# Two transformer blocks on one core: token halves at the norms, next splits drawn forward

## The chip, the cores and the metric

One core of one Trainium2 chip. The metric is the device time of one execution in microseconds, lower is better. The engines are named as in the profile: PE (TensorE), ACT (ScalarE), DVE (VectorE), POOL (GpSimd), SP (the queue that issues the loads and stores); they run side by side and meet only at semaphores, and each takes its instructions in order.

## What is computed

x is 256 tokens by 2048 channels, all float32. Two blocks follow one another. Each is a mixer and a SwiGLU feed-forward, both with a residual; the second is modulated by a vector c. Cut to what matters here:

```
# block 1
x = x + hybrid_mixer_1(rms_norm(x) * g)             # projections, two kinds of attention, w_out
x = x + (silu(h @ w_gate) * (h @ w_up)) @ w_down    # h = rms_norm(x) * g
# block 2; sh, sc, g1, g2 from silu(c) @ ada_w + ada_b
h = rms_norm(x, mix_pre_g) * (1 + sc1) + sh1
y = attention and depthwise convolution of h @ w_in, @ w_out
x = x + g1 * rms_norm(y, mix_post_g)
h = rms_norm(x, ffn_pre_g) * (1 + sc2) + sh2
y = (silu(h @ w_gate) * (h @ w_up)) @ w_down
x = x + g2 * rms_norm(y, ffn_post_g)
```

## The kernel before, in words

**Products.** Every large product runs in chunks of 512 output columns (CW). The 256 tokens are two tiles of 128 (TT = 2, called tile 0 and tile 1, or token halves). A chunk walks over the contraction in units of two blocks of 128 (KPU = 2): 8 units for a width of 2048, and 8, 8 or 6 for the groups of w_down. To keep float32 accuracy each operand is split into a high part and the rest: `w_hi` and `w_lo` for a weight unit, `act_hi`/`act_lo` or `mid_hi`/`mid_lo` for the activations. A unit is twelve products of 128 x 128 by 128 x 512 (lines 918, 919, 924): high by high, low by high and high by low, for two blocks and two tiles. Both tiles' accumulators (`acc(C)`, two PSUM banks; the next chunk uses the other two) are filled side by side.

**Weights.** SP loads a unit of raw weights (512 KB, line 619) into one of four raw slots as soon as the low split of the unit four before is done. ACT copies it to `w_hi` (line 1292), DVE subtracts to get `w_lo` (line 1676). There are four split slots: ACT and DVE wait before unit U until PE has finished unit U - 4 (semaphore `parts_used`, counted once per unit). In a chunk's unit 3 ACT and DVE take up the accumulators of the chunk before (`pre`): for w_down a sum into `x_res` or `y_acc`, with squares on ACT where a norm follows. DVE also forms the modulation rows between its splits (`ada_step`, line 1653); PE sums them over partitions at unit 5 (lines 940, 943), DVE keeps the result (`ada_keep`).

**Norms.** Three norms stand where nothing can be prepared in advance, since they need the whole product before them:
- norm A, after the first feed-forward (statistic 2): `last_add` takes the last accumulators into `x_res`, ACT squares them with a row sum (line 1095), DVE reduces (`mean_root`, line 1433), ACT takes the root, DVE the reciprocal (line 1435).
- norm B, after the second output projection (statistics 3 and 4): the same for y, with a gate product in place of the sum, then `gated_add` (x += y * rstd, eight pieces of 512 columns, line 1769), then squares of all of x (eight more, in turn with the pieces), and a second root.
- the tail (statistic 5), after the last chunk: sum, squares, gate products (line 1573), root, the eight pieces of `gated_add`, and four stores of 512 KB (line 672).

**The head chunk** behind norms A and B (`S_IN2[0]`, `S_FFN2[0]`) makes its own activations unit by unit: ACT and DVE scale the rows of tile 0 and 1 by rstd (`rows`, lines 1115 and 1443, into one of two `ysb` slots), PE turns them (`turn_rows`, line 825, four transposes), DVE multiplies by scale and adds shift (line 1458, `zsb`), ACT writes the high part (`norm_hi`, line 1123), DVE the low part (`low`, line 1532), and PE multiplies. The order of each engine's work is written out by hand in the two functions called `first_split`. Before the change ACT's turn for unit u is: rows of u+1, high part of u-1, w_hi of u. DVE's turn is: rows of u+1, modulate u, w_lo of u, low part of u. PE turns the rows of unit u+2 after the products of unit u, and begins unit u once its low part is there.

Of the kernel before, what the change touches and what calls it, by code (L numbers as in the profile page):

```python
# [14 lines left out]
def build_two_blocks(nc, io, out):  # L15
# [239 lines left out]
    LAST_U = {"in1": U_CMP, "out2": S_OUT2[-1]["U"] + NU, "in2": S_IN2[-1]["U"] + NU}  # L255
# [47 lines left out]
    with top:  # L303
# [4 lines left out]
        def sem(name):  # L308
            return top.enter_context(nc.semaphore(name))
# [181 lines left out]
        x_updated, out_stored = sem("x_updated"), sem("out_stored")  # L491
# [56 lines left out]

        def squares(i):

            return i * TT * (D // CW) - (D // CW if i else 0)
# [13 lines left out]
        def _(sp):  # L565
# [103 lines left out]
            for t in range(TT):  # L669
                for h in range(2):  # L670
                    sp.wait_ge(x_updated, 4 * (TT + t) + 2 * h + 2)
                    sp.dma_start(out[0, t * P:(t + 1) * P, h * D // 2:(h + 1) * D // 2],
                                 x_res[:, t, h * D // 2:(h + 1) * D // 2]).then_inc(out_stored, 16)
            sp.wait_ge(out_stored, 16 * 2 * TT)
# [82 lines left out]
        def _(pe):  # L757
# [134 lines left out]

            def gemm(c, r, before=lambda u: None, after=lambda u: None):
                hi, lo = (act_hi, act_lo) if c["st"] == "act" else (mid_hi, mid_lo)
                C, nu = c["C"], c["nu"]
                A_ = acc(C)
                for u in range(nu):
# [13 lines left out]
                    U = c["U"] + u  # L911
                    s = U % SPLIT_SLOTS
                    pe.wait_ge(hi_done, at(U + 1, r, 2 * nu))
                    for kk in range(KPU):
                        k = KPU * u + kk
                        for t in range(TT):
                            h_, l_ = hi[:, k, t * P:(t + 1) * P], lo[:, k, t * P:(t + 1) * P]
                            pe.matmul(A_[t][:, :], h_, w_hi[:, s, kk, :], start=(k == 0), stop=False)  # L918
                            pe.matmul(A_[t][:, :], l_, w_hi[:, s, kk, :], start=False, stop=False)  # L919
                    pe.wait_ge(lo_done, at(U + 1, r, 2 * nu))  # L920
                    for kk in range(KPU):
                        k = KPU * u + kk
                        for t in range(TT):
                            ins = pe.matmul(A_[t][:, :], hi[:, k, t * P:(t + 1) * P], w_lo[:, s, kk, :], start=False,  # L924
                                            stop=(k == KPU * nu - 1))
                    ins.then_inc(parts_used, 1)
# [156 lines left out]
        def _(act):  # L1083
# [7 lines left out]
            n_sq = [0]  # L1091

            def square(i, t, q, src):

                act.activation(ysb[:, 0, :], src, ACT.Square, accum_out=sq_sum[:, i, t, q:q + 1]).then_inc(ss_act, 1)  # L1095
                n_sq[0] += 1
                act.wait_ge(ss_act, n_sq[0])
# [19 lines left out]

            def first_split(c, n, i_stat):
# [251 lines left out]
            pre(LAST_FFN1, LAST_C["ffn1"], None)  # L1370
# [35 lines left out]
            act.wait_ge(parts_used, LAST_U["out2"])  # L1406
            pre(LAST_OUT2, LAST_C["out2"], None)
# [9 lines left out]
            pre(LAST_FFN2, LAST_C["ffn2"], None)  # L1417
            root(5)
# [3 lines left out]
        def _(dve):  # L1422
# [7 lines left out]
            def mean_root(i):  # L1430

                dve.wait_ge(ss_act, squares(i + 1))
                dve.tensor_reduce(mean_sq[:, i, :], sq_sum[:, i, :, :], AX.X, ALU.add).then_inc(ms_ready, 1)
# [12 lines left out]
            def first_split(c, n, i_stat):  # L1446

                def before(u):
                    i = n * NU + u
                    if u + 1 < NU:  # L1450
                        rows(i + 1, i_stat)
# [10 lines left out]
                def after(u):  # L1462
                    low(n * NU + u, u)

                rows(n * NU, i_stat)
                split(c, None, before, after)
# [69 lines left out]
            def pre(prev, C, r):  # L1536
# [17 lines left out]
                if kind == "add":  # L1554
# [3 lines left out]
                    for t in range(TT):  # L1558
                        o = d[:, t, cols_n]
                        if how == "gated_copy":  # L1560
                            dve.wait_ge(ss_act, squares(i) + TT * n + t + 1)
# [7 lines left out]
                    if how == "gated_sum":  # L1569
                        for t in range(TT):  # L1570
                            dve.wait_ge(ss_act, squares(i) + TT * n + t + 1)
# [192 lines left out]
            def gated_add(i_stat, base):  # L1764

                for t in range(TT):
                    for q in range(D // CW):
                        cols_q = slice(q * CW, (q + 1) * CW)
                        dve.scalar_tensor_tensor(x_res[:, t, cols_q], y_acc[:, t, cols_q], rstd[:, i_stat, t:t + 1],
# [167 lines left out]
```

## Time and profile before

| | us |
|---|---|
| median of three runs (2327.63 to 2329.49) | 2328.12 |
| the profiled execution | 2329.24 |
| its span | 2327.4 |
| PE busy | 2261.6 |
| DVE busy | 1520.7 |
| ACT busy | 1090.1 |

The span is the time from the first to the last record of the profile; the execution's own time is 1.8 us longer. Busy time counts the matmuls as modelled by the profiler, which overlap one another, so a start-to-start distance says more of PE's pace than a duration does. An "idle before" in brackets is the time that the engine stood still ahead of the row, with the instruction that released it.

### The profile page before, as it was taken

Reading aid. Unit: us, or ns where it says so; the run is one execution under the profiler, and the core shown is the slowest. Engines: PE = TensorE matmul, PEld = TensorE weight load, DVE = VectorE, ACT = ScalarE, POOL = GpSimd, SP = SyncE. Lnnn points to the kernel's source line nnn. Section 1 sums busy time; section 2 is a strip of 40 time slices with the busy share of each in tenths; the row PEclk is TensorE's granted clock in tenths of the full one; section 3 lists DMA queues with packets and bytes.
Section 4 is the critical chain, followed back from the end, with each engine's and each line's share of the span. In section 5 each row is a group of like instructions: output and inputs, shape, how many; then the busy total and the mean of one; then the engine's idle time right before and its main releaser. Section 6 shows DMA issues by size and latency. Waiting matters only on the chain.

```text
span 2327.4 us, 29351 instructions
## 1 busy us (share of the span) xinstructions
PE 2261.6 (97%) x10344; PEld 1870.2 (80%) x10344; DVE 1520.7 (65%) x1971; ACT 1090.1 (47%) x1520; POOL 163.8 (7%) x178
## 2 busy tenths in 40 slices
PE   8999999999999999999989999989999999999997
PEld 6888777888888888888878887767888888888886
DVE  5445467767777777777766886867777544554555
ACT  5565354544434444334445775645443344444443
POOL 4000000000000000000000885000000000000000
PEclk9999999999999999999999999999999999999999
DMA  7556507778888888888766664666887666666663
GB/s 218 179 177 195 151 32 265 239 250 281 276 284 280 280 278 276 286 282 275 262 208 199 191 184 123 234 218 205 280 282 257 191 191 189 192 191 191 191 181 135
DMA packets 274359, 511.79 MB, mean 220 GB/s; under 512 B 20055, under 2 KB 28933, under 8 KB 273980
## 3 DMA queue, kind: packets, MB, share of 16 engines
q1 hardware_dynamic: 270108, 509.94, 69.0%
q8 instruction: 71, 1.16, 0.2%
q10 hardware_dynamic: 4128, 0.26, 0.1%
q14 instruction: 52, 0.43, 0.1%
HBM read 508.04 MB, written 2.10 MB: 219 GB/s over the span
## 4 chain that ended last, share of the span: by engine, by line
PE 93%; DVE 3%; issue 2%; ACT 1%; DMA 1%; SPq 0%; DVEq 0%; ACTq 0%
PE bank L918 29%; PE bank L919 29%; PE bank L924 29%; PE bank L876 1%; PE bank L953 1%; PE bank L1020 1%; PE bank L940 1%; PE bank L890 1%; DVE w_lo L1676 0%; PE bank L825 0%; ACT w_hi L1292 0%; ACT ysb L1095 0%; PE bank L982 0%; PE bank L970 0%; DVE ada_acc L1653 0%
## 5 line engine op out<-in xcount | busy, mean ns | idle before, releaser
L1676 DVE TENSOR_TENSOR w_lo<-raw,w_hi 128x1024 fp32r<-128x1024 f32 x760 | 936.4, 1235 | 601.4 <-ACT w_hi L1292 593.2
L1292 ACT ACTIVATE w_hi<-raw 128x1024 fp32r<-128x1024 f32 x760 | 803.7, 1061 | 971.7 <-PE bank L924 913.0
L918 PE MATMUL bank<-w_hi,act_hi 128*128 128x512 f32 x2080 | 821.0, 395 | 7.4 <-issue 4.0
L919 PE MATMUL bank<-w_hi,act_lo 128*128 128x512 f32 x2080 | 813.7, 391 | 0.0
L924 PE MATMUL bank<-w_lo,act_hi 128*128 128x512 f32 x2080 | 558.2, 390 | 0.0
L918 PEld LDWEIGHTS bank<-w_hi,act_hi 128*128 128x128 f32 x2080 | 392.5, 189 | 89.8 <-issue 5.5
L924 PEld LDWEIGHTS bank<-w_lo,act_hi 128*128 128x128 f32 x2080 | 392.3, 189 | 82.6
L919 PEld LDWEIGHTS bank<-w_hi,act_lo 128*128 128x128 f32 x2080 | 392.6, 189 | 80.4 <-issue 0.7
L918 PE MATMUL bank<-w_hi,mid_hi 128*128 128x512 f32 x960 | 377.7, 393 | 5.1 <-DVE mid_lo L1608 3.1
L919 PE MATMUL bank<-w_hi,mid_lo 128*128 128x512 f32 x960 | 373.9, 389 | 0.0
L1653 DVE SCALAR_TENSOR_TENSOR ada_acc<-ada_raw,c_act,ada_acc 128x512 f32<-128x512 f32 x360 | 269.7, 749 | 7.7 <-DMA ada_raw<-in_ada_w 0.4
L924 PE MATMUL bank<-w_lo,mid_hi 128*128 128x512 f32 x960 | 256.8, 389 | 0.0
L918 PEld LDWEIGHTS bank<-w_hi,mid_hi 128*128 128x128 f32 x960 | 180.2, 188 | 44.8 <-DVE mid_lo L1608 3.6
L919 PEld LDWEIGHTS bank<-w_hi,mid_lo 128*128 128x128 f32 x960 | 180.3, 188 | 38.0 <-issue 1.2
L924 PEld LDWEIGHTS bank<-w_lo,mid_hi 128*128 128x128 f32 x960 | 180.2, 188 | 37.8
L750 POOL TENSOR_TENSOR convT<-convT,ada_raw 128x256 f32<-128x256 f32 x120 | 131.1, 1115 | 22.9 <-ACT ada_raw L1281 19.0
L742 POOL TENSOR_SCALAR convT<-uT,conv_w_cols,cols 128x256 f32<-128x256 f32 x4 | 3.2, 796 | 911.4 <-DVE uT L1614 911.4
L1281 ACT ACTIVATE ada_raw<-uT,conv_w_cols 128x256 f32<-128x256 f32 x120 | 53.5, 497 | 0.0
L1608 DVE TENSOR_TENSOR mid_lo<-bank,mid_hi 128x512 f32 (+1 forms) x44 | 28.3, 686 | 37.5 <-ACT mid_hi L1265 37.5
L1633 DVE SCALAR_TENSOR_TENSOR bank<-uT,conv_w_cols,bank 128x256 f32<-128x256 f32 x116 | 51.4, 480 | 0.5
L1265 ACT ACTIVATE mid_hi<-bank 128x512 f32 (+1 forms) x44 | 24.0, 597 | 52.5 <-PE bank L876 52.5
L1323 ACT ACTIVATE prob<-cost,row_min 128x128 f32<-128x128 f32 x64 | 28.7, 450 | 40.0 <-DVE row_min L1741 36.3
(246 smaller groups left out, 929.8 us busy)
## 6 DMA issues: line engine op xcount, KB each, us to landing
ada_raw<-in_ada_w SPq DMA_DIRECT2D x192, 512.0 KB, 5.2
raw<-in_w_gate SPq DMA_DIRECT2D x176, 512.0 KB, 4.4
raw<-in_w_up SPq DMA_DIRECT2D x176, 512.0 KB, 4.5
raw<-in_w_down SPq DMA_DIRECT2D x176, 512.0 KB, 4.2
raw<-in_w_in SPq DMA_DIRECT2D x168, 512.0 KB, 3.7
raw<-in_w_out SPq DMA_DIRECT2D x64, 512.0 KB, 5.4
raw<-in_cmp_w_k SPq DMA_DIRECT2D x4, 512.0 KB, 4.4
raw<-in_cmp_w_v SPq DMA_DIRECT2D x4, 512.0 KB, 4.4
```

The lines of the kernel that those rows point to most:

```text
L750: pool.tensor_tensor(convT[:, g, :], convT[:, g, :], conv_tmp[:, n % N_TMP, :], ALU.add).then_inc(conv_pool, 1)
L918: pe.matmul(A_[t][:, :], h_, w_hi[:, s, kk, :], start=(k == 0), stop=False)
L919: pe.matmul(A_[t][:, :], l_, w_hi[:, s, kk, :], start=False, stop=False)
L924: ins = pe.matmul(A_[t][:, :], hi[:, k, t * P:(t + 1) * P], w_lo[:, s, kk, :], start=False, stop=(k == KPU * nu - 1))
L1265: act.activation(mid_hi[:, bass.ds(k0, 4), t * P:(t + 1) * P], TURN[t][:, :].rearrange("p (k t) -> p k t", t=P), ACT.Copy).then_inc(mid_hi ...
L1281: act.activation(conv_tmp[:, n % N_TMP, :], uT[:, g, k:k + T], ACT.Copy, scale=conv_w_cols[:, g, k:k + 1]).then_inc(conv_prod, 1)
L1292: act.activation(w_hi[:, U % SPLIT_SLOTS].rearrange("p k n -> p (k n)"), raw[:, R % RAW_SLOTS].rearrange("p k n -> p (k n)"), ACT.Copy).th ...
L1323: act.activation(prob[:, i % 2, c0:c0 + n], cost[:, i % 2, c0:c0 + n], ACT.Exp, bias=row_min[:, i % 2, t:t + 1], scale=-1.0, accum_out=row ...
L1608: dve.tensor_tensor(mid_lo[:, bass.ds(k0, 4), t * P:(t + 1) * P], TURN[t][:, :].rearrange("p (k t) -> p k t", t=P), mid_hi[:, bass.ds(k0, ...
L1633: ins = dve.scalar_tensor_tensor(o, src, wk, part, ALU.mult, ALU.add)
L1653: ins = dve.scalar_tensor_tensor(ada_acc[:, :], w, cc, ada_acc[:, :], ALU.mult, ALU.add)
L1676: dve.tensor_tensor(w_lo[:, U % SPLIT_SLOTS].rearrange("p k n -> p (k n)"), raw[:, R % RAW_SLOTS].rearrange("p k n -> p (k n)"), w_hi[:, U ...
```

## The change

- **Token halves.** In the last chunk before norm A and before norm B the last unit is done for tile 0 first, with a signal of its own (`half_done`), then for tile 1. In the very last chunk the last four units are done so. The adds and squares of the two tiles wait and run separately (`last_add`, `last_square`). In the tail tile 0's whole chain (square, root, reciprocal, gated sum) goes ahead of tile 1's.
- **Splits ahead.** Before the last add of norms A and B, ACT and DVE split the first three units of the head chunk (`EARLY_HEAD = 3`); inside the head chunk they split unit u+3 in the turn of unit u.
- **Order in the head chunk.** ACT's turn for unit u: w_hi of u+3, rows of u+2, high part of u. DVE's: rows of u+2, modulate u+1, low part of u, w_lo of u+3. PE's products of a unit: high by w_hi (needs the high part), high by w_lo, low by w_hi (needs the low part).
- **Pieces.** The gated sum and squares of norm B go in four pieces of 1024 columns in place of eight of 512. In the tail tile 0 takes two pieces of 1024, tile 1 one of 1024 and two of 512, each stored when done: five stores.
- The column modulation of the last block and the scale and shift of the head move behind the last adds of norm A, ahead of its reduction; the gate row of norm B is kept before the third early split.

The diff, cut to its core ("..." marks what is left out):

```diff
+    TAIL = S_FFN2[-1]
+    BY_TILE = {S_FFN1[-1]["C"]: 1, S_OUT2[-1]["C"]: 2, TAIL["C"]: 3}
+    HEADS = (S_IN2[0]["C"], S_FFN2[0]["C"])
+    EARLY_HEAD = 3
...
@@ sync
-            for t in range(TT):
-                for h in range(2):
-                    sp.wait_ge(x_updated, 4 * (TT + t) + 2 * h + 2)
-                    sp.dma_start(out[0, t * P:(t + 1) * P, h * D // 2:(h + 1) * D // 2], ...
+            for h in range(2):
+                sp.wait_ge(x_out, h + 1)
+                sp.dma_start(out[0, 0:P, h * D // 2:(h + 1) * D // 2], ...
+            for n, (c0, c1) in enumerate(((0, 1024), (1024, 1536), (1536, D))):
+                sp.wait_ge(x_out, 3 + n)
+                sp.dma_start(out[0, P:T, c0:c1], x_res[:, 1, c0:c1]).then_inc(out_stored, 16)
...
@@ tensor
-                gemm(c, None, lambda u: pe.wait_ge(act_lo_done, n * NU + u + 1), after)
+                gemm(c, None, lambda u: pe.wait_ge(act_hi_done, n * NU + u + 1), after)
...
+            def products(c, r, u, tiles):
...
+                pe.wait_ge(hi_done, at(U + 1, r, 2 * nu))
+                if n is not None:
+                    part(hi, w_hi)
+                    pe.wait_ge(lo_done, U + 1)
+                    part(hi, w_lo)
+                    pe.wait_ge(act_lo_done, n * NU + u + 1)
+                    return part(lo, w_hi, stop=True)
...
+                by_tile = {TAIL["C"]: SPLIT_SLOTS}.get(C, 1) if C in BY_TILE else 0
...
+                    if u < nu - by_tile:
+                        products(c, r, u, range(TT)).then_inc(parts_used, 1)
+                    elif u == nu - by_tile:
+                        for uu in range(u, nu):
+                            ins = products(c, None, uu, [0])
+                        ins.then_inc(half_done, 1)
+                        for uu in range(u, nu):
+                            products(c, None, uu, [1]).then_inc(parts_used, 1)
...
@@ scalar
+            def last_square(prev, C, t):
...
             def first_split(c, n, i_stat):
...
-                def before(u):
-                    if u + 1 < NU:
-                        rows(n * NU + u + 1, i_stat)
-                    if u >= 1:
-                        norm_hi(u - 1)
-
                 rows(n * NU, i_stat)
-                split(c, None, before)
-                norm_hi(NU - 1)
+                rows(n * NU + 1, i_stat)
+                for u in range(NU):
+                    if u + EARLY_HEAD < NU:
+                        split(c, None, units=[u + EARLY_HEAD])
+                    if u + 2 < NU:
+                        rows(n * NU + u + 2, i_stat)
+                    norm_hi(u)
...
             root_table()
-            pre(LAST_FFN1, LAST_C["ffn1"], None)
+            split(S_IN2[0], None, units=range(EARLY_HEAD))
+            for t in range(TT):
+                last_square(LAST_FFN1, LAST_C["ffn1"], t)
             root(2)
...
             for t in range(TT):
-                for q in range(D // CW):
-                    act.wait_ge(x_updated, 4 * t + q + 1)
-                    square(4, t, q, x_res[:, t, q * CW:(q + 1) * CW])
+                for q in range(2):
+                    act.wait_ge(x_new, 2 * t + q + 1)
+                    square(4, t, q, x_res[:, t, q * D // 2:(q + 1) * D // 2])
...
@@ vector, first_split
+                rows(n * NU, i_stat)
+                rows(n * NU + 1, i_stat)
+                modulate(0)
+                for u in range(NU):
+                    if u + 2 < NU:
+                        rows(n * NU + u + 2, i_stat)
+                    if u + 1 < NU:
+                        modulate(u + 1)
                     low(n * NU + u, u)
+                    if u + EARLY_HEAD < NU:
+                        split(c, None, units=[u + EARLY_HEAD])
...
-            last_add(LAST_FFN1, LAST_C["ffn1"], S_FFN1[-1]["U"] + S_FFN1[-1]["nu"], KEEP_FFN1)
-            mean_root(2)
-
+            split(S_IN2[0], None, units=range(EARLY_HEAD))
+            for t in range(TT):
+                last_add(LAST_FFN1, LAST_C["ffn1"], t)
+            ada_keep(KEEP_FFN1, None)
...
+            mean_root(2)
             first_split(S_IN2[0], 2, 2)
...
-            last_add(LAST_OUT2, LAST_C["out2"], LAST_U["out2"], KEEP_OUT2)
+            split(S_FFN2[0], None, units=range(EARLY_HEAD - 1))
+            ada_keep(KEEP_OUT2, None)
+            dve.wait_ge(ada_out, KEEP_OUT2["blk"] + 1)
+            split(S_FFN2[0], None, units=[EARLY_HEAD - 1])
+            for t in range(TT):
+                last_add(LAST_OUT2, LAST_C["out2"], t)
             mean_root(3)
-            gated_add(3, 0)
+            gated_add()
...
-            mean_root(5)
-            dve.wait_ge(y_gated, TT * (D // CW))
-            gated_add(5, TT * (D // CW))
+            q3 = slice(D - CW, D)
+            for t in range(TT):
+                last_add(LAST_FFN2, LAST_C["ffn2"], t)
+                dve.wait_ge(ss_act, SQ_AT[5, t, 3])
+                dve.tensor_tensor(y_acc[:, t, q3], y_acc[:, t, q3], gate_row2[:, q3], ALU.mult).then_inc(y_gated, 1)
+                dve.tensor_reduce(mean_sq[:, 5, t:t + 1], sq_sum[:, 5, t, :], AX.X, ALU.add).then_inc(ms_end, 1)
...
```

## Rows read from the trace of the kernel before

**Rows 1.** The page, part 1: busy time of PE.

```profile
PE 2261.6 (97%) x10344; PEld 1870.2 (80%) x10344; DVE 1520.7 (65%) x1971; ACT 1090.1 (47%) x1520; POOL 163.8 (7%) x178
```

**Rows 2.** Timeline of PE, norm A: start us, us, engine, line, op.

```profile
1206.06 1.94 PE L825 MATMUL bank<-ident,ysb 128*128 128x128 f32 x8 [5.12 <-DVE ysb L1443]
1210.02 0.77 PE L918 MATMUL bank<-w_hi,act_hi 128*128 128x512 f32 x1 [2.02 <-issue]
...
1214.83 0.60 PE L825 MATMUL bank<-ident,ysb 128*128 128x128 f32 x4
...
1217.12 1.08 PE L924 MATMUL bank<-w_lo,act_hi 128*128 128x512 f32 x4
1218.03 0.60 PE L825 MATMUL bank<-ident,ysb 128*128 128x128 f32 x4
```

**Rows 3.** Timeline of ACT, norm A and head chunk.

```profile
1204.99 0.91 ACT L1115 ACTIVATE ysb<-x_res,rstd 128x256 f32<-128x256 f32 x2 [0.23 <-DVE rstd L1435]
...
1208.76 1.04 ACT L1292 ACTIVATE w_hi<-raw 128x1024 fp32r<-128x1024 f32 x1
1209.70 0.49 ACT L1115 ACTIVATE ysb<-x_res,rstd 128x256 f32<-128x256 f32 x1
...
1216.50 0.64 ACT L1123 ACTIVATE act_hi<-zsb 128x512 fp32r<-128x512 f32 x1 [0.46 <-DVE zsb L1458]
```

**Rows 4.** Timeline of DVE, norm A and head chunk.

```profile
1196.66 3.17 DVE L1653 SCALAR_TENSOR_TENSOR ada_acc<-ada_raw,c_act,ada_acc 128x512 f32<-128x512 f32 x4
...
1201.24 1.29 DVE L1566 TENSOR_TENSOR x_res<-bank,x_res 128x512 f32<-128x512 f32 x2
1204.21 0.16 DVE L1433 TENSOR_REDUCE mean_sq<-sq_sum 128x2 f32<-128x8 f32 x1 [1.68 <-ACT ysb L1095]
...
1207.19 0.99 DVE L1458 TENSOR_SCALAR zsb<-bank,norm_scale,norm_shift 128x256 f32<-128x256 f32 x2 [1.01 <-PE bank L825]
...
1234.13 3.50 DVE L1676 TENSOR_TENSOR w_lo<-raw,w_hi 128x1024 fp32r<-128x1024 f32 x3
```

**Rows 5.** Timelines of PE, ACT and DVE, norm B.

```profile
1558.60 1.07 PE L924 MATMUL bank<-w_lo,mid_hi 128*128 128x512 f32 x4
1570.98 1.97 PE L825 MATMUL bank<-ident,ysb 128*128 128x128 f32 x8 [11.31 <-ACT ysb L1115]
...
1559.77 0.60 ACT L1095 ACTIVATE ysb<-bank 128x512 f32<-128x512 f32 x1 [9.21 <-PE bank L924]
...
1560.56 1.34 DVE L1562 TENSOR_TENSOR y_acc<-bank,gate_row 128x512 f32<-128x512 f32 x2 [0.16 <-ACT ysb L1095]
...
1562.72 5.39 DVE L1769 SCALAR_TENSOR_TENSOR x_res<-y_acc,rstd,x_res 128x512 f32<-128x512 f32 x8
1569.63 0.16 DVE L1433 TENSOR_REDUCE mean_sq<-sq_sum 128x2 f32<-128x8 f32 x1 [1.52 <-ACT ysb L1095]
```

**Rows 6.** Timelines of PE and DVE in the tail, and the stores' time to landing.

```profile
2313.09 1.07 PE L924 MATMUL bank<-w_lo,mid_hi 128*128 128x512 f32 x4
2314.19 1.29 DVE L1566 TENSOR_TENSOR y_acc<-bank,y_acc 128x512 f32<-128x512 f32 x2 [7.74 <-PE bank L924]
...
2316.33 1.45 DVE L1573 TENSOR_TENSOR y_acc<-y_acc,gate_row 128x512 f32<-128x512 f32 x2 [0.85 <-ACT ysb L1095]
2317.70 0.15 DVE L1433 TENSOR_REDUCE mean_sq<-sq_sum 128x2 f32<-128x8 f32 x1
...
2318.48 5.39 DVE L1769 SCALAR_TENSOR_TENSOR x_res<-y_acc,rstd,x_res 128x512 f32<-128x512 f32 x8
...
DMA to landing us min/median/max: 3.0/3.1/3.3
```

**Rows 7.** Busy times by stretch (PE, PEld, DVE, ACT, POOL; PEclk, DMA, GB/s); an attention row.

```profile
1210.00:1212.00 2.00, 1.98 (x5) 1.61 (x6) 2.00 (x4) 1.08 (x3) 0.00 (x0) 0.50 0.68 188
...
1450.00:1455.00 5.00, 2.64 (x15) 1.85 (x14) 4.92 (x17) 2.85 (x7) 0.00 (x0) 1.00 0.01 3
...
1453.17 0.55 PE L970 MATMUL bank<-ident,prob 128*128 128x128 f32 x3 [1.85 <-DVE prob L1755]
```

More of the change, by code:

```diff
@@ L891, in consume, with part @@
                 ins.then_inc(turned, 1)
+            def products(c, r, u, tiles):
+                hi, lo = (act_hi, act_lo) if c["st"] == "act" else (mid_hi, mid_lo)
+                A_, nu, U = acc(c["C"]), c["nu"], c["U"] + u
+                s = U % SPLIT_SLOTS
+                n = HEADS.index(c["C"]) + 2 if c["C"] in HEADS else None
+                def part(a, w, stop=False):
+                    for kk in range(KPU):
+                        k = KPU * u + kk
+                        for t in tiles:
+                            ins = pe.matmul(A_[t][:, :], a[:, k, t * P:(t + 1) * P], w[:, s, kk, :],
+                                            start=(k == 0 and a is hi and w is w_hi),
+                                            stop=(stop and k == KPU * nu - 1))
+                    return ins
+                pe.wait_ge(hi_done, at(U + 1, r, 2 * nu))
[5 more added lines that the diff above has]
+                    return part(lo, w_hi, stop=True)
+                for kk in range(KPU):
+                    k = KPU * u + kk
+                    for t in tiles:
+                        h_, l_ = hi[:, k, t * P:(t + 1) * P], lo[:, k, t * P:(t + 1) * P]
+                        pe.matmul(A_[t][:, :], h_, w_hi[:, s, kk, :], start=(k == 0), stop=False)
+                        pe.matmul(A_[t][:, :], l_, w_hi[:, s, kk, :], start=False, stop=False)
+                pe.wait_ge(lo_done, at(U + 1, r, 2 * nu))
+                return part(hi, w_lo, stop=True)
             def gemm(c, r, before=lambda u: None, after=lambda u: None):
-                hi, lo = (act_hi, act_lo) if c["st"] == "act" else (mid_hi, mid_lo)
                 C, nu = c["C"], c["nu"]
-                A_ = acc(C)
+                by_tile = {TAIL["C"]: SPLIT_SLOTS}.get(C, 1) if C in BY_TILE else 0
                 for u in range(nu):
@@ L910, in gemm @@
                     before(u)
[L911 to L926, printed above, removed]
+                    if u < nu - by_tile:
[6 more added lines that the diff above has]
+                            products(c, None, uu, [1]).then_inc(parts_used, 1)
                     after(u)
@@ L1416, in _ @@
             root_table()
-            pre(LAST_FFN2, LAST_C["ffn2"], None)
-            root(5)
+            for t in range(TT):
+                last_square(LAST_FFN2, LAST_C["ffn2"], t)
+                act.wait_ge(ms_end, t + 1)
+                act.activation(std[:, 5, t:t + 1], mean_sq[:, 5, t:t + 1], ACT.Sqrt, bias=consts[:, 0:1],
+                               scale=1.0 / D).then_inc(std_end, 1)
         @block.vector
@@ L1430, in mean_root @@
             def mean_root(i):
-                dve.wait_ge(ss_act, squares(i + 1))
-                dve.tensor_reduce(mean_sq[:, i, :], sq_sum[:, i, :, :], AX.X, ALU.add).then_inc(ms_ready, 1)
+                n = 2 if i == 4 else D // CW
+                dve.wait_ge(ss_act, SQ_AT[i, 0 if i == 0 else TT - 1, n - 1])
+                dve.tensor_reduce(mean_sq[:, i, :], sq_sum[:, i, :, 0:n], AX.X, ALU.add).then_inc(ms_ready, 1)
                 dve.wait_ge(std_ready, i + 1)
@@ L1446, in first_split, with modulate @@
             def first_split(c, n, i_stat):
-                def before(u):
+                def modulate(u):
                     i = n * NU + u
-                    if u + 1 < NU:
-                        rows(i + 1, i_stat)
                     dve.wait_ge(xn_turned, i + 1)
@@ new lines, in gated_add, with gated_out @@
+            def gated_add():
+                for t in range(TT):
+                    for h in range(2):
+                        cols_h = slice(h * D // 2, (h + 1) * D // 2)
+                        dve.scalar_tensor_tensor(x_res[:, t, cols_h], y_acc[:, t, cols_h], rstd[:, 3, t:t + 1],
+                                                 x_res[:, t, cols_h], ALU.mult, ALU.add).then_inc(x_new, 1)
+                dve.wait_ge(x_new, 2 * TT)
+            def gated_out(t, c0, c1):
+                dve.scalar_tensor_tensor(x_res[:, t, c0:c1], y_acc[:, t, c0:c1], rstd[:, 5, t:t + 1],
+                                         x_res[:, t, c0:c1], ALU.mult, ALU.add).then_inc(x_out, 1)
```

103 lines of the change are left out of this document (71 added, 32 removed).

## The prediction

> **What bounds the kernel now.** The page comes first: PE is busy for 2261.6 of 2327.4 us [rows 1], so a change can only gain where PE stands idle, and loses wherever PE is made to wait. The timeline of PE alone then shows where it stands idle around the three norms touched: from 1200.94 to 1206.06 and again until the first product at 1210.02 (norm A, between the first feed-forward and the second input projection) [rows 2]; from 1559.67 to 1570.98 (norm B, between the second output projection and the second feed-forward) [rows 5]; and from 2314.16 to the end of the span at 2327.4 (the tail) [rows 6]. The timelines of DVE and ACT in the same stretches give the chain that fills each gap: add the last accumulator, square, reduce, square root, reciprocal, scale the rows, turn them, modulate, split high and low. In the head chunk behind the norm PE then runs from unit to unit with no wait: 3.20 us each [rows 2], which is twelve products of 0.227 us (four in 0.91), four transposes and the restart behind them. That last reading matters most, since this head has nothing to gain and can only be disturbed.
>
> **The tail, by token half.** The last four units of the last chunk do tile 0 first, so tile 0 is complete 24 products, 5.44 us, before 2314.16, at 2308.72. The products are as many as before and two running into one bank already follow each other at 0.227 us, so the order costs PE nothing; the splits of the last unit are now due 4.1 us after the pass over tile 0 begins near 2303.2, while ACT and DVE together need about 2 x 0.94 + 1.22 = 3.1 us for the last two units from there. If that cover failed PE would lose 1 us or so.
> DVE's chain for one tile: add 0.65, 0.85 to the gate product (the square on ACT is in it), gate 0.70, and 0.78 from the reduction to the first sum [rows 6]. A sum of 512 columns takes 5.39/8 = 0.67; one of 1024 lies between 1.14 (w_lo, 1024 wide, back to back [rows 4]) and 1.35 (two of 512). I take 1.20, nearer to w_lo, which has the same width and two wide inputs too. Tile 0: 2308.75 + 0.65 + 0.85 + 0.70 + 0.78 + 2 x 1.20 = 2314.13, just free for tile 1 at 2314.19. Tile 1: 2314.19 + 2.98 = 2317.17, then 1.20 + 0.67 + 0.75 = 2319.8. Before, the last sum ended at 2323.87: 4.1 us gained. The last store shrinks from 512 to 256 KB. Four of 512 KB left 1.35 us apart and each landed in 3.0 to 3.3 us [rows 6], so half the size is worth 0 to 0.68 us; I take 0.4, since part of those 3.1 us cannot be transfer. **Tail: -4.5** (-3.9 to -4.9). The Trainium skill ("DMA: Bandwidth & Descriptors", Anatomy of one DMA) gives a DMA a fixed part of about 2 us beside bytes over a rate; by it the store would save near 0.6, the sum 0.2 more. No run before this change shows a smaller store.
>
> **Norm A.** DVE is held by the modulation sums until 1199.83 and began the last add at 1201.24 [rows 4]. Now three w_lo splits stand before it (3.50 for three [rows 4]): the add starts at 1203.25, 2.0 late, though tile 0 has long been ready. From the first add to the reduction took 2.97; with tile 0's square beside tile 1's add it is 2.35: reduction at 1205.60, 1.4 late. The four small norm operations (0.58 between reciprocal and DVE's rows) now lie beside the squares. ACT's first row starts 0.78 after the reduction and takes 0.5 [rows 3]: PE turns at 1206.95, 0.9 late. Modulated columns start 1.13 later and take 0.99, high part 0.04 + 0.63, PE 0.10: first product at 1209.84, because neither a w_lo nor the low part stands between any more (3.96 us from transposes to product becomes 2.9). **Norm A: -0.2** (-1 to +1). Half-by-half finishing of one unit is worth nothing here, since DVE is late.
>
> **Norm B.** DVE is idle before it, so the early splits are nearly free. w_hi of the third unit waits for unit 6, whose last product ends one unit (2.72) before 1559.67, and ends near 1558.1, its w_lo near 1559.35; tile 0's gated copy follows, tile 1's at 1560.56 as before, and the reduction comes one copy (0.65) earlier. The gated sum took 6.91 us from first sum to second reduction (1562.72 to 1569.63), ruled by eight squares of 0.76 [rows 5]. With four pieces it is 1.28 + 3 x 1.20 + 0.05 + one square of 1024 (0.76 + 0.41, the step by which ACT's 1024-wide split exceeds its 512-wide one) + 0.1 = 6.2: 0.7 gained. The shorter way from transposes to product gives 1.07 as at A. **Norm B: -2.4** (-1.5 to -3).
>
> **The head chunk, twice.** Here the change puts a new wait ahead of urgent work. ACT's loop over units now reads: split unit u+3, scale rows of unit u+2, write the high part of unit u. There are four split slots, so w_hi of unit u+3 overwrites the slot of unit u-1 and waits until PE has finished unit u-1. The high part of unit u stands behind that wait in ACT's queue, and PE cannot begin unit u without it. The old loop split unit u itself, whose slot had been free for units: no wait fell between. So for u = 1, 2, 3, 4 PE and ACT take turns. Counted from the moment PE has issued unit u-1 (1218.03 in the group that starts at 1217.12 [rows 2]): last product ends +0.17, ACT starts 0.10 later (1559.67 to 1559.77 [rows 5]), w_hi 0.94 (1208.76 to 1209.70), row 0.41 (two in 0.91), high part 0.64 [rows 3], PE's wake 0.10: 2.36. Then 12 x 0.227 + 0.10 for the restart: a unit takes 5.18 instead of 3.20. That is 1.98 us more, four times in a head, in two heads: **+15.8** (1.6 to 2.3 each: +12.8 to +18.4). Unit 0 has no such wait (the unit before it is long done), nor units 5 to 7 (nothing left to split ahead). DVE's queue has the same order less harmfully: it modulates unit u+1 first, writes the low part of u, and only then splits; the low part has eight products (1.8 us) of cover, since the products now take high x high, high x low weight, and low x high last. SP gets raw slots free earlier at both norms and loads earlier into an idle queue: nothing, as the raw data was in time already. Counters and new semaphores: nothing.
>
> **Sum.** -4.5 - 0.2 - 2.4 + 15.8 = +8.7. The profiled execution took 2329.24 us around a span of 2327.4, so it would take 2337.9; it stands 1.12 above the median of 2328.12, which gives **2336.8**.
>
> **Rivals.** (1) *The clock falls.* In the long gap at A PE fell to 1.2 GHz (granted clock 0.50 at 1210 to 1212 [rows 7]) and unit 0 took 4.81 us instead of 2.72 (1210.02 to 1214.83 [rows 2]). If stalls of 2 us between bursts of 3 keep it there, or bring it down again, each unit hit costs 12 x 0.2 = 2.4 us more: one per head gives 2341.6, all eight 2356. Against it: in the second attention PE was busy for 2.64 of 5 us with an idle piece of 1.85 and the granted clock stayed 1.00 [rows 7]. The Trainium skill ("TensorE: Matmul & The Clock Gate", A second HAM failure mode) says frequent short idles between groups can make the clock swing between its levels; by that rule this case is the likelier, by the attention rows it is not. Chance 0.24.
> (2) *Faster: the wait in the head is hidden.* If the slot of unit u-1 were free before PE needs the high part of u, only the savings remain: -7.1, so 2321.0. The place is ACT's split of u+3; it decides below 0.3 us per unit (then 7.1 - 8 x 0.3 = 4.7). For it: the low side tolerates the order. Against it: four slots, and three units ahead plus one in use fill them all. Chance 0.07.
> (3) *No change:* the stall is there but between 0.3 and 1.5 us a unit, because ACT's links run closer than I read them; about 2328. Chance 0.07.
> The forecast itself, the clock as before: 0.62.
>
> **How the numbers follow.** The measurement of this kernel can tell some 0.2%, 4.7 us, from no change. Slower by more than that: forecast and clock case, 0.86; within: 0.07; faster: 0.07. The forecast's own bounds (stalls -3.0 to +2.6, gains +2.0 to -1.7 around the sum) reach down to about 2333; upward the range takes in one or two cold units per head, 2347. Below stay cases 2 and 3.
>
> **What would show it.** In the head chunks: gaps of about 2 us on PE before units 1 to 4, released by ACT's act_hi, and ACT's w_hi there released by PE, unit starts 5.2 apart, then 3.2. At A the last add at about 1203.2; at B 1024-wide sums and squares, and 12.9 us instead of 15.3 from the last product to the first; in the tail the first half's sums ended as PE stops and the last ends 5.6 us after PE. It is wrong if units 1 to 4 still start 3.2 us apart, or if their products run at 0.427 us.

## The result and the profile after

| | before, us | after, us |
|---|---|---|
| median (5 runs each) | 2328.12 | 2338.60 |
| lowest to highest | 2327.63 to 2330.24 | 2337.17 to 2340.06 |
| the profiled execution, its span | 2329.24, 2327.4 | 2338.6, 2336.9 |

The ratio is 1.0044, 95% interval 1.0033 to 1.0056: 10.5 us slower. 2336.8 was forecast, as slower; the span grew by 9.5 where 8.7 was worked out.

The timeline of PE after, norm A and the head chunk behind it (start us, us, engine, line, op; in brackets the idle time before the row and what ended it; line 838 is the turning, line 918 the products):

```profile
1205.58 1.97 PE L838 MATMUL bank<-ident,ysb 128*128 128x128 f32 x8 [5.92 <-ACT ysb L1150]
1208.49 2.04 PE L918 MATMUL bank<-w_hi,act_hi 128*128 128x512 f32 x4 [0.94 <-issue]
...
1213.44 0.60 PE L838 MATMUL bank<-ident,ysb 128*128 128x128 f32 x4
1215.72 1.19 PE L918 MATMUL bank<-w_hi,act_hi 128*128 128x512 f32 x4 [1.69 <-ACT act_hi L1175]
...
1218.58 0.60 PE L838 MATMUL bank<-ident,ysb 128*128 128x128 f32 x4
1221.14 1.21 PE L918 MATMUL bank<-w_hi,act_hi 128*128 128x512 f32 x4 [1.96 <-ACT act_hi L1175]
...
1224.04 0.60 PE L838 MATMUL bank<-ident,ysb 128*128 128x128 f32 x4
1229.19 0.60 PE L838 MATMUL bank<-ident,ysb 128*128 128x128 f32 x4
```

Where [rows 2] had the turnings of two neighbouring units 3.20 us apart (1214.83, 1218.03), they are now 5.14, 5.46, 5.15 and, up to 1234.33, 5.14 apart. In every unit PE waits, and the row that releases it is ACT's high part. The timeline of ACT for the third of these units says why ACT is late:

```profile
1224.30 1.06 ACT L1343 ACTIVATE w_hi<-raw 128x1024 fp32r<-128x1024 f32 x1 [3.21 <-PE bank L918]
1225.26 0.49 ACT L1150 ACTIVATE ysb<-x_res,rstd 128x256 f32<-128x256 f32 x1
1225.66 0.61 ACT L1175 ACTIVATE act_hi<-zsb 128x512 fp32r<-128x512 f32 x1
```

It stood idle for 3.21 us until PE had finished a unit, then did the split that is not urgent, the row, and only then the high part that PE needs.

The timeline of DVE, norm A, against [rows 4]: three `w_lo` splits now stand between the modulation sums and the last add, and the reduction, at 1204.21 before, comes at 1204.23.

```profile
1195.38 3.18 DVE L1715 SCALAR_TENSOR_TENSOR ada_acc<-ada_raw,c_act,ada_acc 128x512 f32<-128x512 f32 x4
1198.47 3.49 DVE L1738 TENSOR_TENSOR w_lo<-raw,w_hi 128x1024 fp32r<-128x1024 f32 x3
1201.88 1.41 DVE L1841 TENSOR_TENSOR x_res<-bank,x_res 128x512 f32<-128x512 f32 x2
...
1204.23 0.16 DVE L1491 TENSOR_REDUCE mean_sq<-sq_sum 128x2 f32<-128x8 f32 x1 [0.17 <-ACT ysb L1131]
```

The timelines of DVE and then PE, norm B, against [rows 5]: four sums of 1.2 us in place of eight, 6.22 us from the start of the first sum to the second reduction in place of 6.91, and PE's first product 12.91 us after the end of its last (1567.10) in place of 15.29.

```profile
1569.54 4.87 DVE L1857 SCALAR_TENSOR_TENSOR x_res<-y_acc,rstd,x_res 128x1024 f32<-128x1024 f32 x4
1575.76 0.16 DVE L1491 TENSOR_REDUCE mean_sq<-sq_sum 128x2 f32<-128x4 f32 x1 [1.34 <-ACT zsb L1131]
...
1577.10 1.97 PE L838 MATMUL bank<-ident,ysb 128*128 128x128 f32 x8 [9.99 <-ACT ysb L1150]
1580.01 2.04 PE L918 MATMUL bank<-w_hi,act_hi 128*128 128x512 f32 x4 [0.94 <-issue]
```

The tail, against [rows 6]: the timelines of PE, DVE and SP, and the last three stores' time to landing.

```profile
2326.77 0.61 PE L918 MATMUL bank<-w_lo,mid_hi 128*128 128x512 f32 x2
...
2324.98 2.48 DVE L1863 SCALAR_TENSOR_TENSOR x_res<-y_acc,rstd,x_res 128x1024 f32<-128x1024 f32 x2
...
2330.35 2.61 DVE L1863 SCALAR_TENSOR_TENSOR x_res<-y_acc,rstd,x_res 128x1024 f32<-128x1024 f32 x3
...
2331.67 1.66 SPq L686 DMA_DIRECT2D out_x<-x_res  x3
...
DMA to landing us min/median/max: 2.6/2.7/3.5
```

The last sum ends at 2332.96, 5.58 us after PE's last product (2327.38); before it was 9.71. But from there to the end of the span it is 3.94 us, where it was 3.53 with a last store of twice the size. The three stores of tile 1 land after 2.6, 2.7 and 3.5 us: the last one is the slowest.

**Where the 9.5 us are.** Read off the timelines of PE, in the same cuts for every kernel of this study. Lead is everything up to the end of PE's last product before norm A. Gap: from there to the first product of the head chunk. Head: first product to the sixth turning. Between: from the sixth turning of head A to the last product before norm B; most of it is not touched by the change, and neither is the lead. Rest: from the sixth turning of head B to the end of the span, so the tail is in it. Times are us; the first column is the median of the runs, the others are from the profiled execution.

| kernel | median | lead | gap A | head A | between | gap B | head B | rest |
|---|---|---|---|---|---|---|---|---|
| before | 2328.12 | 1200.15 | 9.87 | 20.83 | 328.82 | 15.29 | 20.96 | 731.48 |
| after | 2338.60 | 1198.87 | 9.62 | 29.16 | 329.45 | 12.91 | 29.37 | 727.52 |
| e1 | 2321.53 | 1195.21 | 9.63 | 22.00 | 331.24 | 12.90 | 21.58 | 727.44 |
| e2 | 2321.74 | 1199.26 | 8.49 | 21.77 | 327.79 | 12.90 | 21.46 | 727.53 |
| e3 (one run) | 2361.19 | 1200.91 | 10.69 | 36.36 | 331.07 | 14.01 | 36.52 | 729.94 |
| e4 (one run) | 2331.82 | 1193.28 | 9.64 | 28.98 | 329.43 | 12.90 | 29.23 | 726.54 |
| e5 | 2321.01 | 1199.18 | 8.50 | 21.01 | 329.72 | 12.90 | 21.72 | 726.47 |
| e6 (one run) | 2345.72 | 1199.57 | 9.56 | 31.06 | 330.15 | 14.01 | 31.13 | 728.32 |
| e7 (one run) | 2321.14 | 1199.94 | 8.49 | 21.80 | 327.81 | 13.56 | 21.18 | 726.52 |
| e8 | 2317.46 | 1199.29 | 6.23 | 21.26 | 328.37 | 12.90 | 20.96 | 726.59 |
| e9 | 2319.82 | 1197.45 | 6.17 | 21.02 | 331.10 | 12.91 | 21.13 | 726.42 |
| e10 (one run) | 2322.87 | 1197.52 | 8.50 | 22.12 | 331.14 | 13.57 | 21.41 | 726.74 |

Lead (1193.3 to 1200.9) and between (327.8 to 331.2) vary by more than most of the effects here, though the edits do not aim at them, so small differences are read from the gaps and heads and not from totals. The between goes with the granted clock of the second attention: it stayed 1.00 in before, e2 and e7 (327.8 to 328.8) and was 0.72 and 0.66 over 1445 to 1455 in e1 and e9 (331.2 and 331.1). Part of either head is a first unit at 1.2 GHz, whose length moves with where the clock rises: the spacing of the later turnings is the cleaner measure.

### The profile page after: what moved, and what is told of

Its sections match the earlier page's. It is cut to its first block, busy times and chain, and to the rows that moved or that the text cites. A ratio compares the mean times of both kernels' runs of the same rounds, so it can differ in the third digit from the quotient of the medians.

```text
span 2336.9 us, 29335 instructions
## 1 busy us (share of the span) xinstructions
PE 2265.4 (97%) x10344; PEld 1871.5 (80%) x10344; DVE 1521.7 (65%) x1966; ACT 1086.2 (46%) x1513; POOL 165.1 (7%) x178
## 4 chain that ended last, share of the span: by engine, by line
PE 91%; DVE 3%; ACT 2%; issue 2%; DMA 1%; SPq 0%; DVEq 0%; ACTq 0%
PE bank L918 30%; PE bank L934 28%; PE bank L935 28%; DMA raw<-in_w_out 1%; PE bank L990 1%; PE bank L889 1%; PE bank L1057 1%; DVE w_lo L1738 1%; ACT w_hi L1343 1%; PE bank L903 1%; DVE ada_acc L1715 1%; PE bank L977 1%; PE bank L1019 0%; PE bank L1007 0%; PE bank L799 0%
## 5 line engine op out<-in xcount | busy, mean ns | idle before, releaser
L934 PE MATMUL bank<-w_hi,act_hi 128*128 128x512 f32 x2016 | 792.8, 393 | 3.5 <-DVE act_lo L1536 3.5
L935 PE MATMUL bank<-w_hi,act_lo 128*128 128x512 f32 x2016 | 787.0, 390 | 0.0
L934 PEld LDWEIGHTS bank<-w_hi,act_hi 128*128 128x128 f32 x2016 | 379.6, 188 | 81.9 <-DVE act_lo L1536 3.9
L935 PEld LDWEIGHTS bank<-w_hi,act_lo 128*128 128x128 f32 x2016 | 379.8, 188 | 77.9 <-issue 0.7
```

## The experiments

Theory Q: ACT's split of unit u+3 waits for a slot and stands ahead of the high part of unit u. Its rivals: the three splits ahead are too many whatever their place, the new product order slows PE, or the clock. All edits of e1 to e4 are to the changed kernel. The ratios are to runs of the kernel before made beside each experiment: its median was 2329.10 beside e1 to e4, 2329.15 beside e5 to e8, 2328.74 beside e9 and e10.

**e1: the split behind the high part.**

```diff
 for u in range(NU):
-    if u + EARLY_HEAD < NU:
-        split(c, None, units=[u + EARLY_HEAD])
     if u + 2 < NU:
         rows(n * NU + u + 2, i_stat)
     norm_hi(u)
+    if u + EARLY_HEAD < NU:
+        split(c, None, units=[u + EARLY_HEAD])
```

> The changed kernel with one thing moved: in both head chunks ACT's turn for unit u becomes rows of u+2, high part of u, then w_hi of u+3 (the split last instead of first). Everything else as changed. Theory Q (the wait for the slot of unit u-1 stands ahead of the high part in ACT's queue and is the whole loss): PE's gaps of 1.7 to 2.1 us before units 1 to 4 vanish, units start 3.2 us apart, each head takes 27.3 us instead of 35.2 and 35.4, and the time falls by 16.3 us from 2338.6 to about 2322, some 6 us under the kernel before. Rival R (the loss comes from the new order of PE's products and from DVE modulating one unit further ahead, or from three units of splits crowding the four slots whatever the order): the heads stay above 33 us and the time above 2335.

Measured: 2321.53 (2321.38 to 2321.76), ratio to the kernel before .9963 (.9949 to .9976). The heads fell from 29.16 and 29.37 to 22.00 and 21.58. ACT waits as ever for PE, but nothing urgent is behind it. The timelines of ACT and PE in one unit:

```profile
1213.81 1.06 ACT L1343 ACTIVATE w_hi<-raw 128x1024 fp32r<-128x1024 f32 x1 [1.28 <-PE bank L918]
...
1213.55 0.60 PE L838 MATMUL bank<-ident,ysb 128*128 128x128 f32 x4
1213.91 1.18 PE L918 MATMUL bank<-w_hi,act_hi 128*128 128x512 f32 x4
...
1216.88 0.60 PE L838 MATMUL bank<-ident,ysb 128*128 128x128 f32 x4
```

Two lines in another place are worth about 15 us. A unit is 3.33 us, not 3.20: that is taken up in e9. The lead of this kernel happens to be 3.7 us short and its between 1.8 us long, so the total is not evidence to better than 2 us; the heads are.

**e2: two units ahead.**

```diff
-    EARLY_HEAD = 3
+    EARLY_HEAD = 2
```

> The changed kernel with EARLY_HEAD = 2: two units split ahead instead of three, so that ACT's split of unit u+2 needs the slot of unit u-2, free already; the order in ACT's turn stays split, rows, high part. Theory Q: a slot that is free costs no wait in front of the high part, so the gaps before units 1 to 4 vanish here too, heads of 27.3 us, and norm A gains another 1.1 us because one w_lo fewer stands before the last add: about 2321. Rival R by product order: heads as slow as in the changed kernel, 2337. Rival R by crowding would agree with Q here but not in the run that only moves the split.

Measured: 2321.74 (2317.2 to 2324.89), ratio .9963 (.9949 to .9976); heads 21.77 and 21.46. The order of ACT's turn is untouched here; the split now overwrites a slot that PE left a whole unit earlier. Either edit alone removes the stall: the stall needs both, the place in the queue and the fourth slot. The new product order is in both kernels, so it is not the cause either. One `w_lo` less ahead of the last add also takes 1.13 us from gap A (9.62 to 8.49).

**e3: the old product order.** The heads go back to the interleaved products, and PE waits for the low part before it begins a unit.

```diff
-                gemm(c, None, lambda u: pe.wait_ge(act_hi_done, n * NU + u + 1), after)
+                gemm(c, None, lambda u: pe.wait_ge(act_lo_done, n * NU + u + 1), after)
...
-                n = HEADS.index(c["C"]) + 2 if c["C"] in HEADS else None
+                n = None
```

> The changed kernel with PE's products of the head chunks in the order of before (high and low activation by w_hi, then high by w_lo), so that PE waits for the low part before it begins a unit. Theory Q: the product order is no cause; it shortens the turn, since PE now also waits for DVE's low part (0.69 us behind the high part): about 0.75 us more for each of units 0 to 4 in both heads, 7 us slower than the changed kernel, 2346. Rival R by product order: faster than the changed kernel, towards 2330.

Measured: 2361.19, in one run: slower, as theory Q had it and its rival had not, but far past the 2346 expected. Two things were missed. The stalls of units 1 to 4 are 2.5 to 2.8 us, and two of these four units in each head run mostly at 1.2 GHz: such a unit takes 7.3 to 7.6 us, one without 5.9 to 6.2. And the units from 5 on, which had no stall in the changed kernel, wait 1.69 us each (e6 shows why). The timeline of PE in head B (one unit, cut), then busy times by stretch (us, PE, PEld, DVE, ACT, POOL, granted clock, DMA share, GB/s):

```profile
1600.69 0.80 PE L934 MATMUL bank<-w_hi,act_hi 128*128 128x512 f32 x1 [2.48 <-DVE act_lo L1594]
...
1608.26 0.50 PE L934 MATMUL bank<-w_hi,act_hi 128*128 128x512 f32 x1 [2.77 <-DVE act_lo L1594]
```
```profile
1601.00:1603.00 2.00, 2.00 (x6) 1.52 (x6) 1.04 (x2) 0.00 (x0) 0.00 (x0) 0.50 0.04 8
```

**e4: the last two stores as one.**

```diff
-                    gated_out(1, 1024, 1536)
-                    gated_out(1, 1536, D)
+                    gated_out(1, 1024, D)
```

(and the one store for them.)

> The changed kernel with tile 1's last sum and store in two pieces of 1024 columns instead of 1024, 512 and 512. In the changed kernel the span ends 3.94 us after the last sum, in the kernel before 3.53 us with a store twice the size. If the size of the last store decides, the end comes 0.4 to 0.6 us later after the last sum here than 3.94. If the queue of stores issued 0.6 us apart decides, it comes sooner, at 3.5, and with a last sum that ends 0.1 earlier the span falls by about 0.5 us.

Measured: the rest is 726.54 in place of 727.52, so 0.98 better. One run, but the table bears it out: with the last store of 256 KB the rest is 727.44 to 727.53 (after, e1, e2), without it 726.42 to 726.59 (e4, e5, e7 to e9; 726.74 in e10). The last sum ends 5.45 us after PE (1.24 x 2 in place of 2.61), and from there to the end it is 3.09. The landing of the last two stores, 512 KB each:

```profile
DMA to landing us min/median/max: 2.6/2.6/2.6
```

Tile 0's two stores in the same run, also 512 KB and also 1.2 us apart, took 3.0 and 3.4 us. The total of 2331.82 owes 5.6 us to a short lead and says nothing of the tail.

**e5: e2 and e4 together.**

> The kernel with two units split ahead (2321.7 before) and also tile 1's last sum and store in two pieces of 1024. The pieces took about 1 us off the tail of the changed kernel (span from the last transposes of head B on: 726.5 for 727.5). If the two edits add: 2320.7 as a median, heads and gaps as with two units ahead (gap A 8.5, head A 21.8, gap B 12.9, head B 21.5 us). If the tail gain was chance of one execution, the stretch from the last transposes of head B to the end stays at 727.5. One thing blurs a comparison below 5 us: an issue of ACT's small weight load near 27 us took 6.5 us in some executions and 2.9 in others.

Measured: 2321.01 (2316.91 to 2324.11), ratio .9965 (.9953 to .9978), rest 726.47, gap A 8.50. The two add up. The edits from here on are to e5.

**e6: e5 with the old product order,** the edit of e3.

> The same two edits, and PE's products in the head chunks in the order of before, each unit begun when its low part is there. The new order made the steady unit longer: 3.32 us from transposes to transposes against 3.20 before. If the order alone does that, units are 3.20 apart again; the first product comes 1.1 us later (it waits for the low part), so gap A 9.6 and gap B 14.0; from the first product to the sixth transposes 21.2 instead of 21.8: all in all 0.5 us slower per head. If 3.32 comes from something else (the rows scaled one unit further ahead, say), units stay 3.32 apart and each head loses 1.1 us.

Measured: 2345.72 in one run, units 5.14 to 5.26 us apart: the expectation failed. The gaps came as expected (9.56 and 14.01), so the new order is worth 1.1 us in each gap. But PE waits 1.69 us before each unit for DVE. The timelines of PE and DVE:

```profile
1219.52 0.60 PE L838 MATMUL bank<-ident,ysb 128*128 128x128 f32 x4
1221.81 0.50 PE L934 MATMUL bank<-w_hi,act_hi 128*128 128x512 f32 x1 [1.69 <-DVE act_lo L1594]
...
1220.16 1.00 DVE L1514 TENSOR_SCALAR zsb<-bank,norm_scale,norm_shift 128x256 f32<-128x256 f32 x2 [2.15 <-PE bank L838]
1221.08 0.68 DVE L1594 TENSOR_TENSOR act_lo<-zsb,act_hi 128x512 fp32r<-128x512 f32 x1
```

DVE's turn is: modulate u+1, then low part of u. Modulating u+1 needs PE's turning of u+1, which follows the products of u-1; so if PE may not begin u without the low part, the two alternate. It is theory Q once more, on DVE. With DVE's turn as it is, its look-ahead works only with the new product order.

**e7: no token halves at norms A and B.** `BY_TILE` keeps the tail alone.

> The same two edits, and the last unit before norms A and B done for both tiles together as before (token halves only at the very end). At A DVE starts its last add 1.9 us after the last product, since two w_lo splits stand before it, so halves are worth nothing there: gap A stays 8.5. At B tile 0's square and gated copy start before the last product ends: without halves gap B grows by one square, 0.75 us, to 13.65. The rival view, that halves carry the gain at both norms (1.3 us earlier each), would show gap A at 9.8 and gap B at 14.2.

Measured: gap A 8.49 (e5 8.50), gap B 13.56 (12.90), and 2321.14. The halves are worth 0.66 at B and nothing at A, where DVE is late and takes both adds in one go. Whether they are worth something at A once DVE is in time (e8) was not tried.

**e8: the last adds ahead of the early `w_lo` at norm A.**

```diff
@@ vector
-            split(S_IN2[0], None, units=range(EARLY_HEAD))
             for t in range(TT):
                 last_add(LAST_FFN1, LAST_C["ffn1"], t)
@@ vector, first_split
                 rows(n * NU + 1, i_stat)
+                if c is S_IN2[0]:
+                    split(c, None, units=[0])
                 modulate(0)
...
+                    if c is S_IN2[0] and u == 0:
+                        split(c, None, units=[1])
```

> The same two edits, and at norm A DVE takes the two last adds before any early split; its first w_lo is made while PE turns the rows, the second behind the first low part (ACT still splits two high parts ahead). If what kept norm A from gaining is the place of the w_lo splits ahead of the add, the add of tile 0 starts before PE's last product ends, gap A falls from 8.5 to about 6.0 us, and the time to about 2318. If something else holds it (modulation sums, or the sums of PE that the kept column waits for), gap A stays above 7.5.

Measured: gap A 6.23 in place of 8.50; 2317.46 (2316.68 to 2319.14), ratio .9953 (.9937 to .997). The timeline of DVE:

```profile
1195.81 3.18 DVE L1719 SCALAR_TENSOR_TENSOR ada_acc<-ada_raw,c_act,ada_acc 128x512 f32<-128x512 f32 x4
1198.90 1.41 DVE L1845 TENSOR_TENSOR x_res<-bank,x_res 128x512 f32<-128x512 f32 x2
...
1202.57 1.22 DVE L1742 TENSOR_TENSOR w_lo<-raw,w_hi 128x1024 fp32r<-128x1024 f32 x1
```

The last add follows the modulation sums at once, and the split lies in the 1.1 us in which DVE waits for PE's turning anyway.

**e9: e8 with the low part of u ahead of modulating u+1.**

```diff
+                    low(n * NU + u, u)
                     if u + 1 < NU:
                         modulate(u + 1)
...
-                    low(n * NU + u, u)
```

> The version with two units ahead, two last pieces and norm A's additions first, with VectorE's turn in the head reordered: rows u+2, low part u, modulate u+1, low-part weights u+2 (low part u stood behind modulate u+1). Theory R: the units are 3.32 us apart and not 3.20 because low part u, behind modulate u+1, ends .06 us before PE starts on it. Then the units come out 3.20 to 3.21 apart, a head loses .12 x 5 to 7 = .6 to .8, and the whole is some 1.5 us shorter, 2316. Rival: modulate u+1 now ends later, ACT's rows of u+1 wait for it, and the units stay 3.32 or grow; the whole is 2317.5 or more.

Measured, first the timeline of PE in e8 and then in e9:

```profile
1213.48 0.60 PE L838 MATMUL bank<-ident,ysb 128*128 128x128 f32 x4
...
1215.77 1.20 PE L918 MATMUL bank<-w_hi,act_lo 128*128 128x512 f32 x4
1216.80 0.60 PE L838 MATMUL bank<-ident,ysb 128*128 128x128 f32 x4
```
```profile
1211.83 0.60 PE L838 MATMUL bank<-ident,ysb 128*128 128x128 f32 x4
...
1214.12 1.08 PE L918 MATMUL bank<-w_hi,act_lo 128*128 128x512 f32 x4
1215.04 0.60 PE L838 MATMUL bank<-ident,ysb 128*128 128x128 f32 x4
```

The units are 3.19 to 3.21 apart in place of 3.32 to 3.34, as theory R has it: the first to the sixth turning take 16.01 and 16.03 us in e9, 16.62 and 16.66 in e8. How 0.12 us is lost shows in DVE's low part and in PEld, the loading of the low part into PE ahead of its products; two rows of e8, then one of e9:

```profile
1215.03 0.68 DVE L1598 TENSOR_TENSOR act_lo<-zsb,act_hi 128x512 fp32r<-128x512 f32 x1
1215.77 0.76 PEld L918 LDWEIGHTS bank<-w_hi,act_lo 128*128 128x128 f32 x4 [0.27 <-DVE act_lo L1598]
```
```profile
1213.89 0.88 PEld L918 LDWEIGHTS bank<-w_hi,act_lo 128*128 128x128 f32 x4
```

In e9 the load starts 0.23 us ahead of the product (1214.12). In e8 the low part ends at 1215.71, only 0.06 before the product's start at 1215.77, and the load waits 0.27 us for it. The total did not follow: 2319.82 (2309.09 to 2321.22), ratio .9957 (.9942 to .9973), not apart from e8's. In the profiled runs e9 lost the 1.2 us of both heads, and more, in the second attention, which neither edit touches. The granted clock there, e8 first, then e9:

```profile
1435.00:1450.00 15.00, 11.86 (x64) 9.42 (x64) 9.57 (x42) 8.94 (x28) 0.00 (x0) 1.00 0.00 1
1450.00:1465.00 15.00, 11.50 (x54) 9.36 (x55) 9.69 (x27) 11.74 (x28) 0.00 (x0) 0.90 0.35 109
```
```profile
1435.00:1450.00 15.00, 11.76 (x59) 9.40 (x60) 9.34 (x39) 9.13 (x32) 0.00 (x0) 0.91 0.01 2
1450.00:1465.00 15.00, 11.89 (x53) 9.49 (x52) 8.91 (x25) 9.48 (x23) 0.00 (x0) 0.84 0.36 106
```

Whether e9 is better than e8 over many runs stays open.

**e10: e5 with norm B in eight pieces of 512.**

> The version with two units ahead and two last pieces, with norm B's gated sum and its squares in eight pieces of 512 again, and nothing else changed. If the four pieces of 1024 are what shortened the gap before norm B beside the half-split order, that gap grows from 12.90 to some 13.6 (ten further instructions' fixed cost, about .1 us each on the slower engine); if they are worth nothing it stays at 12.9.

Measured: gap B 13.57 against 12.90, so the four pieces are worth 0.67.

## Why the prediction was right, and where not

**The head chunk** was the step that decided. Forecast 1.98 a unit, four units, twice: +15.8. From the first product of the head to the start of the next chunk it took 27.11 and 27.24 before, 35.21 and 35.42 after: +8.10 and +8.18, together +16.3. These cuts end at the next chunk's start and not at the sixth turning as in the table; the between and the rest are then shorter by the two last units. The links were as read: ACT's split 0.26 behind the turning (0.27 forecast), a unit 5.14 (5.18). Units 5 to 7 had no stall. e1 and e2 showed the cause, each by one of the two conditions. Not explained: in the second waiting unit of both heads ACT's split began 0.54 behind the turning and not 0.26, which made the stall 1.96 (0.3 us a head).

**Norm A:** forecast -0.2, measured -0.25. The chain held to 0.1: from DVE's last sum to the first add 3.32 (3.42), to the reduction 2.35 (2.35), to PE's turning 1.35 (1.35), to the first product 2.91 (2.89). "Half-by-half is worth nothing here" is borne out by e7.

**Norm B:** forecast -2.4, measured -2.38; the parts are the halves 0.66 (e7), the pieces 0.67 (e10, forecast 0.7), and the shorter way from turning to product: 3.98 us before, 2.91 after. e6 undoes the last of these alone and loses 1.11.

**The tail:** forecast -4.5, measured -3.72. The sums were right (4.13 gained; 4.1). The step that failed is the last store, put at -0.4 because it is half as large: it cost +0.4. Of the last three stores the last, 256 KB, took 3.5 us to land, and the one before it, also 256 KB and also issued 0.66 us behind another, 2.7; e4's last two of 512 KB, 1.2 us apart, took 2.6 each. The Trainium skill ("DMA: Bandwidth & Descriptors", Anatomy of one DMA) gives about 2 us plus bytes over a rate, and gives it for a DMA issued from GpSimd; these are issued from SP. Carried over to them it would have made the last store 0.6 us shorter than one of twice the size (an estimate), and the measurement has the other sign. That the store's neighbours cost it more than its size saved is likely, since the sizes went one way and the landings the other, but it is not shown: stores of one size and one spacing took 2.6 to 3.4 us in e4. The cause stays open; that the small last store costs about 1 us of the rest is shown.

**Not touched:** lead -1.28, between +0.86, to which nothing was assigned. All of it: -1.28 - 0.25 + 8.10 + 0.86 - 2.38 + 8.18 - 3.72 = +9.5. That the number came within 0.8 us is in part luck: the stretches not touched took back 0.42 of the 1.2 us by which the terms of the sum were too low together. The bounds were also added up too tightly: the ranges of the tail and the two norms give +2.7 to -1.8 together, not +2.0 to -1.7.

**The clock, rival 1 (0.24),** did not come about in the heads. Busy times by stretch in the first head after (columns as in [rows 7]), one of five stretches from 1215 to 1240 that all have a granted clock of 1.00:

```profile
1215.00:1220.00 5.00, 3.46 (x16) 2.67 (x16) 2.94 (x6) 1.55 (x3) 0.00 (x0) 1.00 0.23 54
```

The Trainium skill ("TensorE: Matmul & The Clock Gate", A second HAM failure mode) tells of a kernel in which frequent short idles between groups of products let the clock swing; these two heads do not show it, e3 does. But e3 gives no limit: after stalls of 2.48 us some units ran at 2.4 GHz and some at 1.2. And the row that the prediction set against this rival, the attention with its idle piece of 1.85 us and its clock of 1.00, did not hold for the changed kernel. There the same stretch has idle pieces of 1.86 and 1.14 us too, but the clock falls. The timeline of PE, then busy times by stretch:

```profile
1459.50 0.55 PE L1007 MATMUL bank<-ident,prob 128*128 128x128 f32 x3 [1.86 <-DVE prob L1817]
...
1461.96 5.41 PE L1109 MATMUL bank<-conv_sq,ones 128*128 128x256 f32 x16 [1.14 <-ACT conv_sq L1435]
```
```profile
1462.00:1465.00 3.00, 3.00 (x8) 2.40 (x9) 0.00 (x0) 2.37 (x7) 0.00 (x0) 0.54 0.00 0
```

The sixteen products of the second row took 3.72 us before. So the same idle pieces went with either clock in two kernels of this study, and the argument against the rival was weaker than it looked. A chance of 0.24 was not too much, and what decides stays open.

**What was too lightly said:** that DVE's new order was harmless because the low part has 1.8 us of cover. In the steady state the low part is ready only 0.06 us before its product starts (e8), too late for the load ahead of it, and a unit is 3.32 us in place of 3.20 (e9); and the whole cover exists only by the new product order (e6). Beside stalls of 2 us it did not show.

## What to carry to other kernels

When work is drawn ahead, count what the look-ahead and the buffer in use come to: where they fill all slots, the early instruction waits for the consumer, and whatever stands behind it on the same engine is late by that wait. Put the urgent instruction first, or look one less ahead; either alone gave 7.2 to 7.9 us a head here (e1, e2). An early piece of work on an engine that is itself late (`w_lo` before the last add) is not early: behind the add it cost nothing and gap A fell by 2.3 us (e8).

## What was not expected of the hardware

- **The start.** ACT's queue issues a small load near 27 us. In before, after and eight of the experiments this takes ACT's queue 6.3 to 6.9 us, in e1 and e4 2.87 and 3.02, with the same instructions. In the long case ACT stands still and PE waits for it; the timeline of ACT, e4 first, then after:

```profile
27.17 3.02 ACTq L1199 DMA_DIRECT2D w_small<-in_w_in  x1
...
30.24 0.84 ACT L1192 ACTIVATE act_hi<-bank,norm_scale 128x256 fp32r<-128x256 f32 x2 [1.88 <-PE bank L799]
```
```profile
26.53 6.84 ACTq L1199 DMA_DIRECT2D w_small<-in_w_in  x1
...
33.42 0.84 ACT L1192 ACTIVATE act_hi<-bank,norm_scale 128x256 fp32r<-128x256 f32 x2 [5.70 <-issue]
```

PE then stands for 3.2 us in the kernel before and runs most of its next unit at 1.2 GHz. e1 and e4, without the long issue, have the shortest leads of all, 1195.21 and 1193.28. Why it is long or short was not found.

- **A smaller last store was no quicker** where others had been issued 0.66 and 1.33 us before it: 3.94 us from the last sum to the end with 256 KB (after), 3.09 with 512 KB (e4).

- **One length of stall, either clock.** The granted clock stayed 1.00 through four stalls of 1.7 to 2.0 us in each head of the changed kernel, and through the stalls of 1.69 us before the later units of e6. In e3, with stalls of 2.5 to 2.8 us, two of four units in each head ran mostly at 1.2 GHz. Yet in the second attention of the changed kernel it fell after idle pieces of 1.86 and 1.14 us, where the kernel before kept 1.00 with 1.85 and 1.15.
